# Two-part SiLU, per-head fused scalings and one 256-column Gram product per head in a hybrid encoder layer

### Which function is being tuned?

```python
D_MODEL, SEQ, DEPTH, DN_HEADS, DN_HEAD_DIM, SHORT_CONV = 1024, 2048, 1, 4, 128, 4

def reference(x, ...):
    h = rmsnorm(x, norm_mix)
    u = h @ w_in
    y_dn = gated_deltanet(u[qkv], u[z], u[b], u[a], conv_qkv, a_log, dt_bias, o_norm)
    y_cf = conformer_conv(u[rest], w_dw, b_dw, ln_g, ln_b)
    x = x + concat([y_dn, y_cf]) @ w_out
    x = x + hier_moe(rmsnorm(x, norm_ffn), ...)
    return rmsnorm(x, norm_final)

def gated_deltanet(qkv, z, b_logit, a_logit, conv_w, a_log, dt_bias, o_norm):
    qkv = silu(causal_dwconv(qkv, conv_w))            # 4 taps, 12 blocks of 128 channels
    q, k, v = split(qkv)
    beta = sigmoid(b_logit)
    g = -exp(a_log) * softplus(a_logit + dt_bias)
    o = chunked_gated_delta_rule(q, k, v, g, beta)
    o = o * rsqrt(mean(o * o) + EPS) * o_norm
    return o * silu(z)

def chunked_gated_delta_rule(q, k, v, g, beta):       # for each chunk and head
    q, k = l2norm(q) * dk ** -0.5, l2norm(k)
    gc = cumsum(g)
    decay = exp(gc[c] - gc[s])                         # lower triangle
    a_mat = beta * (k k^T) * decay                     # strictly lower
    u, w = solve(a_mat + I, [beta * v, beta * exp(gc) * k])
    qk = (q k^T) * decay
    v_new = u - w S
    o = (q * exp(gc)) S + qk v_new
    S = S * exp(gc_last) + (k * exp(gc_last - gc))^T v_new
```

### What was edited?

- The SiLU is cut in two: keys and queries (8 blocks) after the fifth bank's use, values (4 blocks) at the end. Each part has two table loads.
- The first tap of the short convolution moves from DVE to ACT, as 12 activations with a scale; DVE keeps three taps.
- Pairs of DVE operations of 512 columns become four scalar_tensor_tensor operations of 128 columns, one for each head (by_head): a_mat, right side, state, output sum, output rows. The factor of the state's output is now the product of two factors.
- The two Gram products of a head (k k^T and k q^T) become one product of 256 moving columns into two adjacent banks.
- The order at a group's border changes: PE and ACT run prepare(0) of the new group before the transposes h0 to h3, the key and value transposes come between h1 and h2, both output transposes y0 and y1 of a group are done in the next one, and DVE places the last taps after the first tile's output rows.

```diff
@@ -133,7 +133,7 @@
     rn = sb("qk_rnorm", [P, 8])
     vec = sb("decay_logs", [P, 12])
     evecs = [sb(f"decays{j}", [P, 12]) for j in range(2)]
-    facs_of = [sb(f"row_factors{j}", [P, 4, H]) for j in range(2)]
...
@@ -155,7 +155,7 @@
     S = sb("state", [P, H, P])
     vh = sb("v_new", [P, H, P])
     vd = vb
-    o = sb("o_rows", [P, H, P])
...
@@ -173,6 +173,7 @@
     d_mid = [b[:, 0:P].rearrange("p (h c) -> p h c", h=H) for b in bM]
     d_last = [b[:, P:P + H * 64].rearrange("p (h c) -> p h c", h=H) for b in bM]
     B0, B1, B2, B3, B4 = [v4(b) for b in banks[3:8]]
+    grams = env["bank_row"][:, 4 * 512:6 * 512].rearrange("p (h two n) -> p h two n", h=H, two=2)
...
     def units(g):
         order = [f"h{n}" for n in range(4)]
         if g > 0:
-            order += ["y1"]
+            order += ["y0", "y1"]
         if g < NG - 1:
             order += ["ba"] + [f"c{b}" for b in range(6)]
         else:
             order += ["g0", "g1", "g2", "g3"]
-        if 0 <= g < NG - 1:
-            order += ["z0", "z1", "y0"]
-        else:
-            order += ["z0", "z1"] if g < 0 else ["y0"]
+        if g < NG - 1:
+            order += ["z0", "z1"]
         return {name: n for n, name in enumerate(order)}
...
                 state.after(eng, T - 1)
             else:
-                a_mat.after(eng, T - 1, 1)
-            for h in range(H):
-                eng.matmul(B1[:, h, :], kT[h], kT[h], start=True, stop=True)
+                a_mat.after(eng, T - 1)
             if j == 1:
                 qk_d.after(eng, T - 1)
             else:
                 ktok_in.after(eng, T - 1)
             for h in range(H):
-                ins = eng.matmul(B2[:, h, :], kT[h], qT[h], start=True, stop=True)
+                ins = eng.matmul(grams[:, h, :, :], kT[h], QKV[it.p][:, h:h + H + 1:H, j * P:(j + 1) * P], start=True, stop=True)
...
                     next(quarter, None)
             if it.chain:
-                transposes(it)
+                prepare(it, 0)
+                transposes(it, (0, 1))
                 silu_done.after(eng, it.g)
-                prepare(it, 0)
+                key_value_transposes(it, 0)
+                transposes(it, (2, 3))
                 prepare(it, 1)
                 if it.y_before:
+                    y_transpose(it, it.g - 1, 0)
                     y_transpose(it, it.g - 1, 1)
-                key_value_transposes(it, 0)
                 fill(2)
...
-                y_transpose(it, it.g, 0)
...
                     hist.after(eng, it.g)
                 eng.activation(U[:, 2 * b:2 * b + 2, SHORT - 1:], src[:, :].rearrange("p (c t) -> p c t", c=2),
                                ACT.Copy).then_inc(bank_taken, 1)
+                if b == 0 and it.chain:
+                    ks_full.after(eng, it.g * 2 - 1)
+                it.taken(eng, name)
+                for c in (2 * b, 2 * b + 1):
+                    eng.activation(QKV[nxt][:, c, :], U[:, c, 0:G_TOK], ACT.Identity,
+                                   scale=convw[:, 0, c:c + 1]).then_inc(tap0.sem, 1)
             else:
                 j = int(name[1])
...
-        def silu(it):
+        def silu_keys(it):
+            p = 1 - it.p
+            eng.preload_act_table_set(SILU)
+            conv.after(eng, it.g + 1, 4 * 6)
+            eng.activation(QKV[p][:, 0:8, :], QKV[p][:, 0:8, :], ACT.Silu).then_inc(silu_done.sem, 1)
+            eng.preload_act_table_set(EXP_LN)
+            silu_done.after(eng, it.g + 1, 1)
+            square_tile(it.g + 1, p, 0)
+        def silu_values(it):
+            p = 1 - it.p
             eng.preload_act_table_set(SILU)
             conv.after(eng, it.g + 1)
-            p = 1 - it.p
-            eng.activation(QKV[p][:, :, :], QKV[p][:, :, :], ACT.Silu).then_inc(silu_done.sem, 1)
-        def after_silu(it):
+            eng.activation(QKV[p][:, 8:, :], QKV[p][:, 8:, :], ACT.Silu).then_inc(silu_done.sem, 1)
             eng.preload_act_table_set(EXP_LN)
-            silu_done.after(eng, it.g + 1)
-            square_tile(it.g + 1, 1 - it.p, 0)
         def body(it):
             if it.chain:
-                take_h(it)
                 prepare(it, 0)
+                take_h(it, (0, 1))
+                take_keys(it, 0)
+                take_h(it, (2, 3))
                 prepare(it, 1)
                 if it.y_before:
-                    take_y(it, 1)
-                take_keys(it, 0)
+                    take_y(it, it.g - 1, 0)
+                    take_y(it, it.g - 1, 1)
...
                     take_last_x(it, j)
                 take_new(it, 0)
                 take(it, "c5")
-                if not it.fill:
+                if it.fill:
+                    silu_keys(it)
+                else:
                     take_glu(it, 2)
                 take_keys(it, 1)
                 take(it, "z0")
@@ -852,12 +867,10 @@
                 take_new(it, 1)
                 take(it, "z1")
                 if it.fill:
-                    silu(it)
-                    after_silu(it)
+                    silu_values(it)
                 else:
                     take_glu(it, 3)
                 output_norm(it, 1)
-                take_y(it, 0)
                 return
             take_h(it)
...
                 return
             n = it.g + 1
             dst = QKV[1 - it.p]
-            if half == 0:
-                it.taken(eng, f"c{b}")
-                if b == 0 and it.chain:
-                    ks_full.after(eng, it.g * 2 - 1)
-            for tap in (2 * half, 2 * half + 1):
+            for tap in (1,) if half == 0 else (2, 3):
                 for c in (2 * b, 2 * b + 1):
-                    src = U[:, c, tap:tap + G_TOK]
-                    w = convw[:, tap, c:c + 1]
-                    if tap == 0:
-                        eng.tensor_scalar(dst[:, c, :], src, w, None, ALU.mult).then_inc(conv.sem, 1)
+                    if tap == 1:
+                        tap0.after(eng, n, c + 1)
                     else:
-                        conv.after(eng, n, b * 8 + 2 * (tap - 1) + c % 2 + 1)
-                        eng.scalar_tensor_tensor(out=dst[:, c, :], in0=src, scalar=w, in1=dst[:, c, :],
-                                                 op0=ALU.mult, op1=ALU.add).then_inc(conv.sem, 1)
+                        conv.after(eng, n, b * 6 + 2 * (tap - 2) + c % 2 + 1)
+                    eng.scalar_tensor_tensor(out=dst[:, c, :], in0=U[:, c, tap:tap + G_TOK], scalar=convw[:, tap, c:c + 1],
+                                             in1=dst[:, c, :], op0=ALU.mult, op1=ALU.add).then_inc(conv.sem, 1)
...
             eng.reciprocal(beta[p][:, :, :], ge[:, 0]).then_inc(gate_g.sem, 1)
             eng.tensor_tensor(gt[p][:, :, :], ga[:, 2], mid(nega[:, :], 2), ALU.mult).then_inc(gate_g.sem, 1)
+        def by_head(out, in0, scale, in1, op):
+            for h in range(H):
+                ins = eng.scalar_tensor_tensor(out=out[:, h, :], in0=in0[:, h, :], scalar=scale[:, h:h + 1], in1=in1[:, h, :],
+                                               op0=ALU.mult, op1=op)
+            return ins
...
             eng.tensor_tensor(f, rb, rn[:, 4:8], ALU.mult).then_inc(facs.sem, 1)
             facs.after(eng, T, 2)
...
+            eng.scalar_tensor_tensor(out=fe, in0=f, scalar=-1.0, in1=egc, op0=ALU.mult, op1=ALU.mult).then_inc(facs.sem, 1)
             eng.tensor_scalar(s, rn[:, 0:4], float(P) ** -0.5, None, ALU.mult).then_inc(facs.sem, 1)
+            facs.after(eng, T, 4)
+            eng.tensor_tensor(es, s, egc, ALU.mult).then_inc(facs.sem, 1)
             d_exp.after(eng, T, 1)
             gram_full.after(eng, T)
-            eng.tensor_tensor(A[j][:, :, :], B1, Dl[:, :, :], ALU.mult).then_inc(a_mat.sem, 1)
-            a_mat.after(eng, T, 1)
-            eng.tensor_tensor(A[j][:, :, :], A[j][:, :, :], bcast(f, P), ALU.mult).then_inc(a_mat.sem, 1)
+            by_head(A[j], grams[:, :, 1, :], f, Dl, ALU.mult).then_inc(a_mat.sem, 1)
             du_mask.after(eng, T)
-            eng.tensor_tensor(QKd[j][:, :, :], B2, Du[:, :, :], ALU.mult).then_inc(qk_d.sem, 1)
+            eng.tensor_tensor(QKd[j][:, :, :], grams[:, :, 0, :], Du[:, :, :], ALU.mult).then_inc(qk_d.sem, 1)
             masked.after(eng, T)
             eng.tensor_reduce(rows_A[:, j, :].rearrange("p (h c) -> p h c", c=BASE),
                               A_base[:, :, :].rearrange("p h (b c) -> p h c b", c=BASE), AX.X, ALU.add).then_inc(reduced.sem, 1)
...
         def right_side(it, j):
             T = it.g * 2 + j
             ks_full.after(eng, T, 1)
-            eng.tensor_tensor(R[:, :, :], B3, bcast(facs_of[j][:, 2], P), ALU.mult).then_inc(rhs.sem, 1)
-            rhs.after(eng, T, 1)
+            facs.after(eng, T)
             vb_in.after(eng, T)
-            eng.tensor_tensor(R[:, :, :], vb[:, :, :], R[:, :, :], ALU.subtract).then_inc(rhs.sem, 1)
+            by_head(R, B3, facs_of[j][:, 2], vb, ALU.add).then_inc(rhs.sem, 1)
         def from_state(it, j):
             T = it.g * 2 + j
```

(82 more changed lines are left out.)

10 lines of the change are left out of this document (4 added, 6 removed).

### What does the profiler show before the change?

The page is one execution under the profiler, slowest core; times in us unless marked ns, Lnnn a source line. Parts: engine busy times, 40 slices in busy tenths (PEclk is TensorE's granted clock), DMA queues, the critical chain, the costliest instruction groups (busy, mean ns, idle before and its releaser), DMA issues.

```text
span 2416.2 us, 41934 instructions
## 1 busy us (share of the span) xinstructions
PE 2225.9 (92%) x13920; PEld 1555.1 (64%) x13921; DVE 1463.6 (61%) x3783; ACT 713.2 (30%) x1765; POOL 356.8 (15%) x359
## 2 busy tenths in 40 slices
PE   7989899898898589999997849999999999999997
PEld 6878879888787466666774435555555555555553
DVE  2677687787786979998999353333333333333333
ACT  2342433323424232222322212232222222222222
POOL 0000000000000000000000003333333333323332
PEclk9989898898898789999998869999999999999999
DMA  5010001000103221111211174857568944899543
GB/s 192 20 27 21 29 10 38 20 20 29 27 21 98 79 82 41 66 58 73 78 62 61 61 288 173 330 209 270 218 258 333 359 181 169 327 410 372 205 172 112
DMA packets 120280, 338.14 MB, mean 140 GB/s; under 512 B 41640, under 2 KB 56104, under 8 KB 103792
## 3 DMA queue, kind: packets, MB, share of 16 engines
q1 hardware_dynamic: 94896, 278.05, 30.4%
q0 software_dynamic: 25280, 58.79, 7.2%
HBM read 293.75 MB, written 66.06 MB: 149 GB/s over the span
## 4 chain that ended last, share of the span: by engine, by line
PE 79%; DVE 11%; ACT 3%; DMA 3%; issue 3%; SPq 0%; POOL 0%; POOLq 0%; DVEq 0%; ACTq 0%
PE bank L2036 23%; PE bank L430 11%; PE bank L2048 11%; PE bank L1366 7%; PE bank L1401 7%; DVE conv_out L1557 4%; PE bank L443 3%; PE bank L2023 2%; PE bank L2044 2%; DMA expert_w<-in_w_up 1%; PE bank L485 1%; PE bank L418 1%; DVE base_blocks L992 1%; DVE base_update L989 1%; PE bank L1431 1%
## 5 line engine op out<-in xcount | busy, mean ns | idle before, releaser
L2036 PE MATMUL bank<-expert_w,gathered_T 128*64 128x256 f32 x4992 | 574.6, 383 | 11.9 <-issue 5.5
L2036 PEld LDWEIGHTS bank<-expert_w,gathered_T 128*64 128x64 f32 x4992 | 354.5, 137 | 230.7 <-issue 62.0
L430 PE MATMUL bank<-hT,mixer_weights 128*128 128x256 f32 x1536 | 341.5, 381 | 0.0
L430 PEld LDWEIGHTS bank<-hT,mixer_weights 128*128 128x128 f32 x1536 | 288.8, 190 | 39.0
L2048 PE MATMUL bank<-expert_w,hidden_T 128*64 128x512 f32 x1248 | 298.2, 598 | 0.0
L2161 DVE COPY gate_rows<-bank 128x128 f32<-128x128 f32 x156 | 45.5, 292 | 313.5 <-ACT sigmoid_gate L2098 313.5
L1366 PE MATMUL bank<-hT,mixer_weights 128*128 128x256 f32 x896 | 197.5, 382 | 0.8 <-ACT hT L1454 0.7
L1557 DVE SCALAR_TENSOR_TENSOR conv_out<-glu,dw_taps,conv_out 128x256 f32<-128x256 f32 x480 | 192.7, 480 | 0.0
L1366 PEld LDWEIGHTS bank<-hT,mixer_weights 128*128 128x128 f32 x896 | 171.4, 191 | 25.2 <-ACT hT L1454 1.6
L1557 DVE SCALAR_TENSOR_TENSOR conv_out<-qkv,dw_taps,conv_out 128x256 f32<-128x256 f32 x420 | 168.9, 478 | 0.0
L2242 POOL DMA_INDIRECT out<-normed_sums,entries_store x78 | 79.3, 1016 | 551.1 <-DVE normed_sums L2156 541.6
(11 more groups left out here) (307 smaller groups left out, 3179.6 us busy)
## 6 DMA issues: line engine op xcount, KB each, us to landing
expert_w<-in_w_gate SPq DMA_DIRECT2D x64, 1024.0 KB, 6.9
expert_w<-in_w_up SPq DMA_DIRECT2D x64, 1024.0 KB, 11.6
expert_w<-in_w_down SPq DMA_DIRECT2D x64, 1024.0 KB
x_group<-in_x SPq DMA_DIRECT2D x16, 1024.0 KB, 5.3
residual<-in_x SPq DMA_DIRECT2D x8, 1024.0 KB, 9.0
x_rows<-x_mixed SPq DMA_DIRECT2D x8, 1024.0 KB, 5.1
h_rows<-h_ffn SPq DMA_DIRECT2D x8, 1024.0 KB, 7.1
mixer_weights<-in_w_in SPq DMA_DIRECT2D x3, 2048.0 KB, 17.0
```

Source lines behind the costliest of these rows:

```text
L430: ins = eng.matmul(dst[:, (q // 2) * G_TOK:(q // 2 + 1) * G_TOK], w_sb[:, k, c * P:(c + 1) * P], hT[:, k, :], start=(k == 0), stop=(k == K ...
L2036: ins = eng.matmul(bGU[part][q * TOK:(q + 1) * TOK, 0:2 * COLS], xT[:, c, j * TOK:(j + 1) * TOK], wgu[half][:, :, k, at:at + COLS], start= ...
```

### How fast was the old version?

| what | value |
|---|---|
| time, median of 3 | 2415.51 us (2413.79 to 2420.72) |
| profiled execution, its time / span | 2418.02 us / 2416.2 us |
| PE busy over the span | 92% |
| DVE busy | 61% |
| ACT busy | 30% |
| 600 to 700 us: PE, DVE, ACT busy | 93.76, 76.69, 34.00 us |
| granted TensorE clock, 600 to 700 us | 0.91 of full speed |
| one load of a ScalarE function table | 1.28 us |

### What happened to the run time?

New time over old: 0.9947, so faster.

The changed kernel takes 2405.8 us (2401.81 to 2409.1, 5 runs) beside 2420.72 us (2413.79 to 2423.56, 5 runs) for the kernel before on the same chip: a ratio of 0.9947, 95% interval 0.9929 to 0.9966, so 0.5% faster. The forecast was no measurable change.

A forecast was written before the change was run, and what follows sets the result against it. The prediction took TensorE to bound the kernel, with change possible only at group borders: +5 us over seven borders, some 3 us back in the last group, sum +2 us. It forecast no measurable change: 2417 us, range 2398 to 2432 us.

The forecast's parts named there:

- The border grows from 25.9 to 26.5 us: At the border between groups: next projection starts at 383.7 against 383.00 us, +5 us over seven borders.
- In the middle of a group the savings buy nothing: Inside a group: TensorE runs without gaps, so savings of VectorE and ScalarE there buy nothing.
- The chain through VectorE and ScalarE sets when h0 is taken: At the border: h2 waits until ScalarE takes h0 behind everything else, about 370.8 us; TensorE idles some 6.6 us.
- Fused operations of 128 columns at 0.28 us: At the border: state, output sum and output rows take VectorE 12 head operations, 0.28 us each, about 3.4 us.
- The Gram product is neutral: At the border's first part: the joined Gram product moves the same columns, so it changes nothing.
- The last group gives 3 us back: In the last group, bound by VectorE's chain: the change gives some 3 us back.
- The other side: full clock after the gap, 2391 us: At the borders: TensorE keeps full clock after the gap, projection near 379, seven borders save 25 us; chance of faster 0.34.

### Why was the prediction wrong?

**The main cause.** The kernel became 0.5% faster (2420.7 to 2405.8 us) by three things in its first pass, the DeltaNet pass. One profiled execution of each kernel shows 13.6 us from them, against 3.9 us of start that changes from run to run. First, over the seven intervals from one group's projection to the next, TensorE was busy 6.1 us less for the same columns, as the granted clock rose from 0.91 to 0.93 of full speed; 5.2 of the 6.1 us lie at the borders between two groups. Second, TensorE's idle time in the seven fell by 3.6 us, from 44.3 to 40.7, of which only 0.9 us lie at the borders and 2.7 inside the groups. Third, the last group, which VectorE's chain bounds, took 86.2 instead of 90.1 us. Shown best is the third: with the order and the SiLU split alone the last group took 88.6 us, with the fused forms, the first tap and the Gram product alone 88.7, with all but the fused forms 89.0, with all but the first tap 86.2.

The chain at the border did not become the shorter one. At one plain border of each kernel (550.8 to 577.1 us before, 548.1 to 573.9 after) TensorE's wait for the chain ended 7.1 us behind the last state product before and 13.9 us after. Behind it stand products that at full clock take 12.4 and 6.8 us (estimates, from the same products where these traces have them at full clock); half clock added 6.7 and 4.8 us, and a last wait 0.4 us after. So by these estimates the new border would be 1.5 us longer than the old one at full clock throughout, and it is 0.5 us shorter because half clock costs 1.9 us less. That half clock alone is worth as much as the change is shown by the kernel before with useless products in TensorE's waits: its intervals fell from 96.9 to 94.2 us, below the changed kernel's 95.5, at a clock of 0.96, and its time was 0.9953 of before.

**"The border grows from 25.9 to 26.5 us" (wrong, and the step that decided).** The forecast for the seven intervals was +5 us, the trace shows -9.7. Three sizes make up the 14.7 us between them.

- *The reference was one border, and a short one: 5 us.* The 25.9 us from the last state product to the first projection product were read at a single border. The seven of the kernel before take 27.1, 26.4, 25.9, 27.2, 26.3, 25.8 and 27.0 us, 26.5 in the mean, mostly by the clock: TensorE's idle time at them is within 5.4 to 6.1 us.
- *The changed border was put 0.9 us too long: 6 us.* Measured are 25.2 to 26.0 us, 25.7 in the mean. The chain was right (h2 13.9 us behind the last state product at a plain border, forecast 13.7). From h2, the third group of transposes, to the projection I had 7 us of products at full clock, 5 us for the clock and 0.7 of waiting; measured were 12.0 us, of which 6.8 are products at full clock (the same ones took 6.8 us where the kernel with the whole SiLU had full clock), so 4.8 for the clock and 0.4 of waiting. At the border on which the forecast was made the clock cost only 1.7 us behind h2. Nor did I see half clock ahead of the wait: the first Gram products ran at it (8 instructions in 3.58 us, 1.89 at full clock), which cost nothing, as it only shortened the idle piece, 5.3 us where 6.6 were forecast. With the two Gram products of a head apart again they ran at full clock at one border, the wait grew from 5.4 to 6.9 us, and h2 came 13.9 us behind the state product in both.
- *The stretch between the borders was left out: 4 us.* Inside the group, too, an interval lost 0.5 us. Of that 0.29 us is TensorE's wait for the decayed v_new, which in the old order stood behind two convolution units more. The prediction put this stretch at nothing because TensorE "runs without gaps" there.

Two readings and a sum of the prediction were off as well, which does not change its answer. The 16 instructions of one column take 1.84 us at full clock (547.91 us after, 569.22 before); the 2.22 us read as full clock still hold some half clock. At full clock the old border holds some 13.5 us of products (an estimate, from the same products at full clock), not 15. And 370.8 us with the 12.7 us that follow is 383.5, not 383.7.

**"In the middle of a group the savings buy nothing" (mostly right).** TensorE runs through it with next to no idle time in both kernels; the 0.29 us above stood at its end.

**"The chain through VectorE and ScalarE sets when h0 is taken" (right).** Last taps forecast for 362.2, measured 362.0; h2 forecast 13.7 us behind the last state product, measured 13.9 at a plain border. With the SiLU whole again, each interval grew by 3.6 us against the changed kernel and the time, taken once, was 2430.4 us.

**"Fused operations of 128 columns at 0.28 us" (right).** Four follow each other at 1.04 us, 0.26 each; the profile shows 0.34 us of duration for one, as they overlap. With the pairs put back the kernel took 0.9958 of before, and lost 2.8 us in the last group.

**"The Gram product is neutral" (not shown to be wrong).** With two products a head, TensorE's busy time was 626.3 against 627.8 us and the last two intervals were the same within 0.1 us, but the other plain ones were 0.1 to 0.7 us longer, in a kernel that was timed once.

**"The last group gives 3 us back" (3.9 measured).** Two sources show in the traces. From the group's first product to the first solved product it lost 2.2 us: the base rows were ready 1.3 us earlier in the group, and the state's scalings cost VectorE 1.0 us less. Most of the 1.3 us is one operation: the unfused scaling of a_mat took 1.66 us there beside an operation of GpSimd, where it takes 0.69 us alone. The rest came at the end: before, TensorE waited 3.15 us for the decayed v_new behind twelve convolution taps. With the order and the split SiLU alone this wait was gone, with the fused forms, the first tap and the Gram product alone it was still 2.6 us. VectorE's timeline there, of the kernel before (the view begins at 840 us, so ten of the twelve taps show):

```profile
839.81 5.17 DVE L1107 SCALAR_TENSOR_TENSOR conv_out<-qkv,dw_taps,conv_out 128x256 f32<-128x256 f32 x10
844.91 0.69 DVE L1047 TENSOR_TENSOR v_scaled<-v_new,decays 128x512 f32<-128x512 f32 x1
```

and of the kernel after, where the decayed v_new goes ahead of eight of the twelve:

```profile
833.75 0.68 DVE L1053 TENSOR_TENSOR v_scaled<-v_new,decays 128x512 f32<-128x512 f32 x1
834.35 2.04 DVE L1106 SCALAR_TENSOR_TENSOR conv_out<-qkv,dw_taps,conv_out 128x256 f32<-128x256 f32 x4
```

**"The other side: full clock after the gap, 2391 us" (right in kind, not in size).** It named the clock as what would make the change faster, with 25 us over seven borders, and busy time fell by 6.1 us. TensorE did not keep full speed after the gap at a plain border (16 instructions of one column in 3.41 us); there was only less behind it to run at half clock.

**What stays open.** Why one border lies better in the clock than the next was not settled. The order alone had a mean interval of 97.3 us and 1.0011 of the time before, the fused forms alone 95.4 us and 0.9974, all together 95.5 us and 0.9947; the interval lengths do not add up, because in a single kernel, the one with the fused forms alone, they differ by 4.6 us (92.7 to 97.4) for the same products, and each kernel was profiled once. So how much of the 6.1 us belongs to which part of the change is not known. Nor is the origin of the "issue" wait at one border, whose interval was up to 3 us longer than its neighbours in three of the kernels.

The Trainium skill, "TensorE: Matmul & The Clock Gate", section "What's actually happening", says that a gate sets the clock by how busy the engine has recently been. The kernels with filled waits agree: the clock rose from 0.91 to 0.96 in the kernel before and from 0.93 to 0.95 in the changed one. What it is worth depends on where it falls: the intervals fell by 2.7 us and by 0.3 us.

### What carries over to other kernels?

Before a border is costed, read all its occurrences, with length, idle time and granted clock in one table: one occurrence was 0.7 us off the mean, where the effect itself was 0.9 us. Where TensorE waits on a chain of other engines, half clock ahead of the wait was free (the wait grew from 5.4 to 6.9 us when it was gone) and half clock behind it was paid (1.7 to 4.9 us a border in the changed kernel); useful work moved into the wait did not gain by itself (the order alone: 1.0011), and useless products there gained as much as the whole change (0.9953). Useful work that is moved forward has to leave the chain as short as it was. At the end of a pass, where nothing fills the chain, put first on the vector engine what the tensor engine waits for.

### What did the runs show of the hardware?

TensorE's clock fell to 1.2 GHz without an idle piece right ahead of it: in the changed kernel, at the plain border near 550 us, the first Gram products ran at half clock (8 instructions in 3.58 us, 1.89 at full clock) behind products of one column and of 128 columns that followed each other with gaps of under 0.2 us, and the transposes behind them were at full clock again (8 in 1.04 us).

An operation of VectorE with both inputs in SBUF was held up while GpSimd worked. In the kernel before (timelines of DVE and POOL):

```profile
384.17 1.66 DVE L968 TENSOR_TENSOR a_mat<-a_mat,row_factors 128x512 f32<-128x512 f32 x1
```

```profile
384.01 1.27 POOL L1195 TENSOR_TENSOR decay_upper<-decay_upper,consts 128x512 f32<-128x512 f32 x1 [4.44 <-ACT decay_upper L758]
```

It took 1.66 us there and 0.69 us where GpSimd was idle (763.80 us); its mean in the pass was 1.27 us. That the two belong together is read from their overlap in time; no run took GpSimd's operation away. The fused form, which reads the Gram product from PSUM, ran beside the same GpSimd operation at its usual length (DVE and POOL after):

```profile
372.58 1.13 DVE L946 SCALAR_TENSOR_TENSOR a_mat<-bank,row_factors,decay_lower 128x128 f32<-128x128 f32 x4
```

```profile
373.01 1.27 POOL L1194 TENSOR_TENSOR decay_upper<-decay_upper,consts 128x512 f32<-128x512 f32 x1 [84.06 <-ACT decay_upper L763]
```

The Trainium skill, "SBUF — State Buffer", in the sections "SBUF: two separate sides" and "Who interferes with whom", has such a lock between a VectorE operation with two SBUF inputs and a GpSimd operation that reads SBUF; the trace agrees for the unfused form, with 0.97 us of hold-up. The form with one tile operand in PSUM was not held up here.
